# Final product and store one step later in a mixture-of-experts loop, with GpSimd and VectorE written out

**Profiler page.** How to read it: one execution, slowest core, us unless ns; L and a number is a source line. 1 busy time by engine, 2 the same in 40 slices (tenths; PEclk the granted TensorE clock), 3 DMA queues, 4 the chain that set the end, 5 groups by cost and what they waited for, 6 DMA issues and landing times. The chain is left out here.

```text
span 979.6 us, 11540 instructions
## 1 busy us (share of the span) xinstructions
PE 858.9 (88%) x3977; PEld 642.5 (66%) x3977; DVE 483.0 (49%) x677; ACT 370.1 (38%) x585; POOL 400.4 (41%) x436
## 2 busy tenths in 40 slices
PE   4999999999799999999995598878787888888883
PEld 3788889996566666688884565555555565555551
DVE  5651101113223444464446656666666666666662
ACT  6222111012233556530222255545545554445531
POOL 4511110000333656231101246666666666666552
PEclk8999999998556999999996599999999999999996
DMA  9211110159110000114937559878877788877610
GB/s 321 88 44 44 44 43 17 44 129 172 42 33 11 22 22 23 54 58 118 336 130 307 205 196 355 325 298 305 311 282 307 297 322 317 318 313 315 243 60 31
DMA packets 53435, 169.01 MB, mean 173 GB/s; under 512 B 18406, under 2 KB 28811, under 8 KB 44812
## 3 DMA queue, kind: packets, MB, share of 16 engines
q1 hardware_dynamic: 34956, 143.19, 40.7%
q0 software_dynamic: 18432, 25.21, 7.5%
HBM read 165.72 MB, written 44.58 MB: 215 GB/s over the span
## 5 line engine op out<-in xcount | busy, mean ns | idle before, releaser
L356 PE MATMUL bank<-gu_hi,xgT_hi 128*128 128x512 f32 x256 | 114.4, 447 | 56.0 <-DVE xgT_lo L1095 56.0
L1089 DVE TENSOR_TENSOR gu_lo<-gu_raw,gu_hi 128x2048 fp32r<-128x2048 f32 x64 | 145.9, 2283 | 3.6 <-ACT gu_hi L725 3.6
L1193 POOL TENSOR_TENSOR bm<-mask,bias_g 128x384 f32<-128x384 f32 x64 | 58.7, 931 | 169.8 <-DMA mask<-c_mask 119.0
L725 ACT ACTIVATE gu_hi<-gu_raw 128x2048 fp32r<-128x2048 f32 x64 | 122.3, 1915 | 0.0
L1580 PE MATMUL bank<-dn_raw,hidT 128*128 128x512 f32 x256 | 118.3, 606 | 2.8 <-ACT hidT L767 2.8
L356 PEld LDWEIGHTS bank<-gu_hi,xgT_hi 128*128 128x128 f32 x256 | 52.2, 204 | 89.7 <-issue 67.0
L357 PE MATMUL bank<-gu_lo,xgT_hi 128*128 128x512 f32 x256 | 106.5, 416 | 0.0
L358 PE MATMUL bank<-gu_hi,xgT_lo 128*128 128x512 f32 x256 | 106.4, 416 | 0.0
L1112 DVE SCALAR_TENSOR_TENSOR of<-yb,ss_y,g_fin 128x1024 f32<-128x1024 f32 x32 | 41.1, 1285 | 127.3 <-POOL ss_y L1259 127.3
L1262 POOL DMA_INDIRECT out<-of,idx_y x32 | 66.3, 2073 | 74.5 <-DVE of L1112 69.8
L1580 PEld LDWEIGHTS bank<-dn_raw,hidT 128*128 128x128 f32 x256 | 47.3, 194 | 50.7 <-issue 50.6
(11 more groups left out here) (213 smaller groups left out, 1661.2 us busy)
## 6 DMA issues: line engine op xcount, KB each, us to landing
gu_raw<-w_gu SPq DMA_DIRECT2D x32, 2048.0 KB
dn_raw<-w_dn SPq DMA_DIRECT2D x32, 1024.0 KB, 5.6
w_raw<-w_in SPq DMA_DIRECT2D x8, 1024.0 KB, 5.3
x_in<-x SPq DMA_DIRECT2D x8, 512.0 KB, 9.4
vk<-v_rows SPq DMA_DIRECT2D x32, 128.0 KB, 4.3
wo_raw<-w_out SPq DMA_DIRECT2D x16, 256.0 KB, 2.8
x_res<-x SPq DMA_DIRECT2D x16, 256.0 KB, 4.1
acc_rows<-h SPq DMA_DIRECT2D x8, 512.0 KB, 4.8
```

Of the source, the lines that this page charges most:

```text
L356: pe.matmul(dst, hi, rhi, start=first, stop=False)
L725: act.activation(gu_hi[h_at][:, 4 * j:4 * j + 4, :], gu_raw[r][:, 4 * j:4 * j + 4, :], ACT.Copy).then_inc(gu_hi_set, 1)
L1089: dve.tensor_tensor(gu_lo[r][:, 4 * j:4 * j + 4, :], gu_raw[r][:, 4 * j:4 * j + 4, :], gu_hi[h_at][:, 4 * j:4 * j + 4, :].bitcast(f32), AL ...
L1193: pool.tensor_tensor(bm[:, m % 3, :].rearrange("p (r w) -> p r w", w=KC), mask[:, q, :].rearrange("p (r w) -> p r w", w=KC), view, ALU.sub ...
```

**Old kernel.**

| | before |
|---|---|
| median of 3 runs | 979.9 us |
| profiled execution, own time | 981.89 us |
| its span | 979.6 us |
| TensorE busy | 858.9 us (88%) |
| VectorE busy | 483.0 us (49%) |
| ScalarE busy | 370.1 us (38%) |
| GpSimd busy | 400.4 us (41%) |

**Computes.**

```python
hn = rmsnorm(h, norm_moe)
# coarse top-1 over 4 groups, then top-2 of that group's 8 experts -> combine (1024 x 32)
y = 0
for e in range(32):
    hdn = silu(hn @ w_gate[e]) * (hn @ w_up[e])        # 1024 -> 256
    y = y + combine[:, e:e + 1] * (hdn @ w_down[e])    # 256 -> 1024
out = rmsnorm(h + y, norm_final)
```

**Patch.**

`finish` and the store of `of` act on expert n-3 instead of n-2 in step n; the root of expert n-2 is still computed in step n. Both leftovers come in the last step. VectorE's and GpSimd's first pass is written out as 33 steps with constant buffer numbers instead of 8 peeled steps around a hardware loop. In that pass the index columns and the weight are read straight from `slot_all`, and the copies `idx_x`, `idx_y` and `w_cur` are left out.

```diff
-        def expert_pass(eng, step, b):
+        def expert_pass(eng, step, b, written_out=False):
...
+            if written_out:
+                for l in range(NF + 1):
+                    peeled(l)
+                return
...
-            def accumulate(m, pm, km):
+            def accumulate(e, m, pm, km):
                 dve.wait_ge(dn_done, m + 1)
-                dve.wait_ge(w_set, m + 1)
+                if isinstance(m, int):
+                    weight = slot_all[:, e, 3:4].bitcast(f32)
+                else:
+                    dve.wait_ge(w_set, m + 1 - NF)
+                    weight = w_cur[:, pm:pm + 1]
                 dve.wait_ge(base_in[pm], 16 * (km + 1))
...
-                if l is None or l >= 2:
-                    finish(n - 2, ring(-2)[0], p, ring(-4))
+                if l is None or l >= 3:
+                    finish(n - 3, ring(-3)[0], (p + 1) % 2, ring(-5))
...
                 if l == NF:
-                    accumulate(n - 1, *ring(-1))
+                    accumulate(l - 1, n - 1, *ring(-1))
+                    finish(n - 2, ring(-2)[0], p, ring(-4))
                     finish(n - 1, ring(-1)[0], (p + 1) % 2, ring(-3))
...
             def gather(e2, n2, p2, k2):
-                pool.tensor_tensor(idx_x[:, p2, :], slot_all[:, e2, 0:1], zero_i[:], ALU.add).then_inc(idxx_set, 1)
-                pool.wait_ge(idxx_set, n2 + 1)
-                pool.sem_inc(idx_seen, 1)
-                pool.indirect_dma_start(xg[:, p2, :], None, hn_dram, bass.IndirectOffsetOnAxis(ap=idx_x[:, p2, :], axis=0),
+                if isinstance(n2, int):
+                    index = slot_all[:, e2, 0:1]
+                else:
...
+                pool.indirect_dma_start(xg[:, p2, :], None, hn_dram, bass.IndirectOffsetOnAxis(ap=index, axis=0),
...
             def fetch_base(e2, m, pm, km):
                 ge(pool, both_stored[pm], 32 * km)
                 ge(pool, fin_set, m - RING + 1)
                 pool.sem_inc(idx_seen, 1)
-                pool.tensor_tensor(idx_y[:, pm, :], slot_all[:, e2, 0:3], zero_i[:].broadcast_to([P, 3]), ALU.add).then_inc(idxy_set, 1)
-                pool.tensor_tensor(w_cur[:, pm:pm + 1], slot_all[:, e2, 3:4].bitcast(f32), zero_i[:].bitcast(f32), ALU.add).then_inc(w_set, 1)
-                pool.wait_ge(idxy_set, m + 1)
-                pool.sem_inc(idx_seen, 1)
...
-            def store_fin(m, pm, po):
+            def root(m, pm):
                 pool.wait_ge(acc_sq, m + 1)
...
                 pool.tensor_tensor(ss_y[:, pm:pm + 1], ss_y[:, pm:pm + 1], half_neg[:, 0:1], ALU.pow).then_inc(y_rs, 1)
+
+            def store_fin(e2, m, pm, po):
                 pool.wait_ge(fin_set, m + 1)
...
                 if l is None or l >= 2:
-                    store_acc(n - 2, ring(-2)[0])
-                    store_fin(n - 2, ring(-2)[0], p)
+                    store_acc(at_step(-2), n - 2, ring(-2)[0])
+                    root(n - 2, ring(-2)[0])
+                if l is None or l >= 3:
+                    store_fin(at_step(-3), n - 3, ring(-3)[0], (p + 1) % 2)
                 if l == NF:
-                    store_acc(n - 1, ring(-1)[0])
-                    store_fin(n - 1, ring(-1)[0], (p + 1) % 2)
+                    store_acc(at_step(-1), n - 1, ring(-1)[0])
+                    root(n - 1, ring(-1)[0])
+                    store_fin(at_step(-2), n - 2, ring(-2)[0], p)
+                    store_fin(at_step(-1), n - 1, ring(-1)[0], (p + 1) % 2)
...
-            all_blocks(pool, step, scatter_slots)
+            all_blocks(pool, step, scatter_slots, written_out=True)
```

More of the change, by code:

```diff
@@ L308, in build @@
             sem(n) for n in ("h_stored", "in_slot_f_set", "sel2_set", "table2_done", "table2_set"))
-        w_set = sem("w_set")
+        w_set, slots_read = sem("w_set"), sem("slots_read")
         acc_set, acc_sq, y_mid, y_rs, fin_set = (sem(n) for n in ("acc_set", "acc_sq", "y_mid", "y_rs", "fin_set"))
@@ L389, in expert_pass, with all_blocks @@
                 peeled(l)
-        def all_blocks(eng, step, before=None):
-            expert_pass(eng, step, 0)
+        def all_blocks(eng, step, before=None, written_out=False):
+            expert_pass(eng, step, 0, written_out)
             eng.wait_ge(most_set, 1)
@@ L548, in _ @@
                 with sp.Fori(1, BLOCKS) as b:
-                    sp.wait_ge(idxx_set, NF * b)
-                    sp.wait_ge(idxy_set, NF * b)
-                    sp.wait_ge(w_set, NF * b)
+                    sp.wait_ge(slots_read, b)
                     sp.dma_start(slot_all[:], slot_dram[bass.ds(b * NF * CAP, NF * CAP), :].rearrange("(e s) b -> s e b", s=CAP))\
@@ L1104, in accumulate @@
                     part = yb[:, pm, 512 * half:512 * half + 512]
-                    last = dve.scalar_tensor_tensor(part, bank[5 + half][:, :], w_cur[:, pm:pm + 1], part, ALU.mult, ALU.add)
+                    last = dve.scalar_tensor_tensor(part, bank[5 + half][:, :], weight, part, ALU.mult, ALU.add)
                 last.then_inc(acc_set, 1)
@@ L1126, in step @@
                     slots_finished()
+                    dve.wait_ge(table2_set, 3)
                     dve.wait_ge(gfin_in, 16)
                 if l is None or l >= 2:
-                    accumulate(n - 2, *ring(-2))
+                    accumulate(None if l is None else l - 2, n - 2, *ring(-2))
                 if more:
                     gu_lo_half(ring(1)[0], (p + 1) % 2, 0, n + 1)
-                if l is None or l >= 2:
-                    finish(n - 2, ring(-2)[0], p, ring(-4))
+                if l is None or l >= 3:
+                    finish(n - 3, ring(-3)[0], (p + 1) % 2, ring(-5))
                 if more:
@@ L1137, in step @@
                 if l == NF:
-                    accumulate(n - 1, *ring(-1))
+                    accumulate(l - 1, n - 1, *ring(-1))
+                    finish(n - 2, ring(-2)[0], p, ring(-4))
                     finish(n - 1, ring(-1)[0], (p + 1) % 2, ring(-3))
-            all_blocks(dve, step, place_all)
+            all_blocks(dve, step, place_all, written_out=True)
         @block.gpsimd
@@ L1226, in gather, with row_index @@
             def gather(e2, n2, p2, k2):
-                pool.tensor_tensor(idx_x[:, p2, :], slot_all[:, e2, 0:1], zero_i[:], ALU.add).then_inc(idxx_set, 1)
-                pool.wait_ge(idxx_set, n2 + 1)
-                pool.sem_inc(idx_seen, 1)
-                pool.indirect_dma_start(xg[:, p2, :], None, hn_dram, bass.IndirectOffsetOnAxis(ap=idx_x[:, p2, :], axis=0),
+                if isinstance(n2, int):
+                    index = slot_all[:, e2, 0:1]
+                else:
+                    index = idx_x[:, p2, :]
+                    pool.tensor_tensor(index, slot_all[:, e2, 0:1], zero_i[:], ALU.add).then_inc(idxx_set, 1)
+                    pool.wait_ge(idxx_set, n2 + 1 - NF)
+                    pool.sem_inc(idx_seen, 1)
+                pool.indirect_dma_start(xg[:, p2, :], None, hn_dram, bass.IndirectOffsetOnAxis(ap=index, axis=0),
                                         bounds_check=T - 1, oob_is_err=False).then_inc(xg_in[p2], 16)
+            def row_index(e2, pm, i):
+                return slot_all[:, e2, i:i + 1] if isinstance(e2, int) else idx_y[:, pm, i:i + 1]
             def fetch_base(e2, m, pm, km):
@@ L1238, in fetch_base, with store_acc @@
                 pool.sem_inc(idx_seen, 1)
-                pool.tensor_tensor(idx_y[:, pm, :], slot_all[:, e2, 0:3], zero_i[:].broadcast_to([P, 3]), ALU.add).then_inc(idxy_set, 1)
-                pool.tensor_tensor(w_cur[:, pm:pm + 1], slot_all[:, e2, 3:4].bitcast(f32), zero_i[:].bitcast(f32), ALU.add).then_inc(w_set, 1)
-                pool.wait_ge(idxy_set, m + 1)
-                pool.sem_inc(idx_seen, 1)
-                pool.indirect_dma_start(yb[:, pm, :], None, acc_dram, bass.IndirectOffsetOnAxis(ap=idx_y[:, pm, 0:1], axis=0),
+                if not isinstance(m, int):
+                    pool.tensor_tensor(idx_y[:, pm, :], slot_all[:, e2, 0:3], zero_i[:].broadcast_to([P, 3]), ALU.add).then_inc(idxy_set, 1)
+                    pool.tensor_tensor(w_cur[:, pm:pm + 1], slot_all[:, e2, 3:4].bitcast(f32), zero_i[:].bitcast(f32), ALU.add).then_inc(w_set, 1)
+                    pool.wait_ge(idxy_set, m + 1 - NF)
+                    pool.sem_inc(idx_seen, 1)
+                    e2 = None
+                pool.indirect_dma_start(yb[:, pm, :], None, acc_dram, bass.IndirectOffsetOnAxis(ap=row_index(e2, pm, 0), axis=0),
                                         bounds_check=T - 1, oob_is_err=False).then_inc(base_in[pm], 16)
-            def store_acc(m, pm):
+            def store_acc(e2, m, pm):
                 pool.wait_ge(acc_set, m + 1)
                 pool.sem_inc(idx_seen, 1)
-                pool.indirect_dma_start(acc_dram, bass.IndirectOffsetOnAxis(ap=idx_y[:, pm, 1:2], axis=0), yb[:, pm, :], None,
+                pool.indirect_dma_start(acc_dram, bass.IndirectOffsetOnAxis(ap=row_index(e2, pm, 1), axis=0), yb[:, pm, :], None,
```

(23 more changed lines are left out.)

**Forecast.** A ring between GpSimd and VectorE, not TensorE, was taken to bound the expert loop; 979.9 - 39 (shorter steps) + 3 (longer end) = 944 us, 8 times in 10 between 920 and 970.

**Outcome.** The edit cost 1.5% of the run time.

The changed kernel takes 998.49 us (median of 10 runs, 988.35 to 1021.42); the kernel before, run beside it, 979.9 us. The ratio is 1.0152, 95% interval 1.0106 to 1.0198: slower by 1.5%, where 944 us were forecast. Executions of a kernel fall into a faster and a slower state: medians here are over all runs, ratios with their intervals over those of the faster state alone. The profiled execution took 1010.15 us and its span is 1007.8 us. In it the attention stage, whose code is the same, ended 26.7 us later than before, at a granted TensorE clock of 0.50 between 300 and 350 us where the kernel before had 0.88.

What follows compares the result with a forecast made beforehand.

Steps and rivals of the forecast that it cites:

- forecast gain of 39 us: Expert loop: a period shorter by 1.4 us in each of some 28 steps saves 39 us.
- GpSimd and VectorE bound the loop, not TensorE: Expert loop before the change: a ring between GpSimd and VectorE sets the 12.8 us period, not TensorE.
- VectorE's wait for the root and GpSimd's wait for `of` leave the step: Each loop step: VectorE's 4.2 us wait for the root and GpSimd's 2.3 us wait for `of` go.
- TensorE alone would need about 10.8 us a step: Expert loop: without its 2.0 us wait for `xgT_lo`, TensorE needs 10.8 of the 12.8 us a step.
- 6 to 8 us for a loaded store: GpSimd's ring in the loop: the final store takes 6 to 8 us to land before the `yb` fetch.
- likeliest period of 11.4 us: Expert loop after the change: likeliest step time 11.4 us, with GpSimd's own ring at 10.5 to 12.5 us.
- The mechanism: GpSimd in step n: the `yb` fetch waits until expert n-4's final store, issued last in step n-1, has landed.
- The other term: GpSimd's ring behind the landing: fetch, sum store and root take an estimated 4.5 us a step.
- the strongest way to the other side: Loop: store lands in 8.5 us or more, GpSimd's ring is 13 us, time 985 us; no chance of its own.
- The end, forecast as 3 us longer: Behind the last sum: two products and two final stores make the end about 3 us longer.

**Why the prediction was wrong.**

**The main cause.** The forecast gain of 39 us did not come, because the shift put the final store (of the normalised row `of`) of expert n-4 right ahead of GpSimd's fetch into the same `yb` buffer. The fetch waits on a semaphore that counts both of the expert's stores, though only the sum store reads that buffer. In 280 us of the loop GpSimd stood 94.3 us in that wait. With the two stores counted apart, so that the fetch waits for the sum store alone and VectorE's reuse of an `of` buffer for the final store alone, and the order of the loop kept, its 32 steps took 371.4 us where three traces with the wait have 403.0, 411.6 and 412.4 us (before the change: 408.1). That kernel took 957.0 us, the kernel before beside it 982.0.

**Why it became slower, and not only no faster.** The second profile of the changed kernel ends 11.6 us later than that of the kernel before. Of these, 5.4 us lie behind the last sum, mostly because GpSimd there waits for all stores of the pass. With these waits moved into a branch that is not taken, the ratio to the kernel before was 1.0006 (0.9948 to 1.0065), no slowdown clear of noise. The other 3.4 us in the steps and 2.8 us ahead of the loop are less than the two traces of the changed kernel differ by in their steps (403.0 and 411.6 us), and no cause is shown for them.

**That GpSimd and VectorE bound the loop, not TensorE: right.** With the shift taken back and the rest of the change kept, GpSimd's index copies were away, TensorE's work was the same, and the kernel took 0.9713 of the time before (0.9665 to 0.9762).

**That VectorE's wait for the root and GpSimd's wait for `of` leave the step: half right.** In 280 us of the loop GpSimd's wait for `of` went from 49.6 us to nothing, and TensorE's for `xgT_lo` fell from 43.4 to 10.0 us. But VectorE's wait for the root only fell from 93.0 to 53.0 us, which fits a root that a late GpSimd computes late in any step; no run tested this by itself.

**That TensorE alone would need about 10.8 us a step: too high.** With the two stores counted on separate semaphores there are stretches of 10.04 us a step, at full granted clock and with the DMA engines busy 94% of the time. It was never the limit in the changed kernel.

**"With 6 to 8 us for a loaded store" and a likeliest period of 11.4 us: the step that failed.** The mechanism was named, the size of its term was not. The sum was the store's landing, about 6.9 us at the likeliest, and 4.5 us for fetch, sum store and root behind it. The landing was bounded by a fetch in the loop (7.9 us) and by the last store on quiet queues (5.6 us), and put between them. In the changed kernel a mean of 9.4 us passed from the start of a final store to the start of the fetch that waits for it (20 turns; 9.3 us in a second trace, 21 turns), and over 8.5 us in half of the turns. Nearly all of it is the landing: in one turn it was 8.34 of 9.23 us. The wait lasted up to 15.7 us. Once the weights were loaded, a final store landed in 4.1 us. The other term was sized rather well: 4.1 us against 4.5. Together they make 13.5 and 13.4 us a turn in that stretch, where the kernel before had 12.8 and 11.4 was forecast. The steps behind the last weight load are shorter, so over all 32 experts a step took 403.0 / 32 = 12.6 us and 411.6 / 32 = 12.9 us, against 408.1 / 32 = 12.75 us before, and the forecast saving of 39 us was about nothing. What was written as the strongest way to the other side, a landing of 8.5 us or more and a ring of 13 us, is what happened; the 985 us that it gave are still below the time measured, for the end was longer than forecast too.

**Why the landing is long.** Taking away 0.9 of 3.1 MB of weights a step lowered the mean time from a final store to the next fetch from 9.4 and 9.3 us to 7.3 us, and the steps from 403.0 and 411.6 us to 374.6 us, with the wait still in the code. So the weight stream is one part of the landing; whether GpSimd's own earlier transfers are another was not tested. The Trainium skill, "DMA: Bandwidth & Descriptors", section "Issuing engines are not separate DMA queues", says that transfers started by GpSimd and by SyncE run on the same 16 engines and interleave; this run agrees, in that fewer bytes loaded by SyncE let GpSimd's stores land sooner.

**The end, forecast as 3 us longer since two products and two final stores stand behind the last sum: 5.4 us in the second profile, and for another reason.** From the last sum to the last store it grew by 0.5 us only (6.35 to 6.9). The rest, 4.9 us, lies behind the last store: the change also makes GpSimd wait for all stores of the pass before it loads the count of the fullest expert and branches, so in the program's order both stand behind the landing. With those waits moved into the branch that is not taken, the last store lay 6.2 us from the end instead of 10.2 to 10.5. The forecast has no term for them.

**The two halves apart.** The shift alone made the kernel slower, 1.0273 (1.0216 to 1.0330); the rest of the change without it (the written-out code, the reads in place and the waits at the end) made it faster, 0.9713 (0.9665 to 0.9762). Both together gave 1.0152. The shift did not just fail to help, it used up all that shorter GpSimd work had gained.

**What stays open.** With separate semaphores the step still has a mean of 11.6 us, 1.6 above its best stretches of 10.04, with TensorE waiting for gathered rows (27.4 us in 280) and GpSimd for sum stores (26.5 us). Whether the index in place changes the length of a landing was not measured by itself.

**What to carry to other kernels.**

When work is moved one step later to break a wait, list every semaphore that the moved work increments, and ask who waits for it next and how much later that is now; a semaphore that counts two transfers makes each waiter wait for the later one. A transfer's landing time under load belongs in the sum with its own measured number: here the same form of store landed in 4.1 us on quiet queues, and beside the weight stream the fetch that waited for it started 9.4 us after it on average. A value from another transfer is no bound on it, and nor is a median over the few transfers that have a landing time: over 5 of 21 it was 10.4 us in one trace of this kernel and 7.5 us in another, with the same mean time to the fetch. Where one engine issues stores, fetches and short computations in one order, a wait for a landing holds up all of them.

**What the runs showed of the hardware.**

On the chain of waits of the first trace of the changed kernel the landing of one form of indirect store varied from 4.4 to 17.2 us within one execution. The experts' token counts differ, so part of that may be the number of rows; the run with less weight traffic shows that the weight loads are another part.

A GpSimd operation on 128 values took 2.24 us instead of 0.19 when it started just behind a large VectorE subtraction, and it ended with it (761.29 + 2.28 = 763.57, 761.38 + 2.24 = 763.62):

```profile
761.29 2.28 DVE L1091 TENSOR_TENSOR gu_lo<-gu_raw,gu_hi 128x2048 fp32r<-128x2048 f32 x1
761.38 2.24 POOL L1275 TENSOR_SCALAR ss_y<-ss_y 128x1 f32<-128x1 f32 x1
```

The Trainium skill, "SBUF — State Buffer", section "SBUF: two separate sides", says that VectorE with two SBUF inputs and a GpSimd operation that reads SBUF share a port pair that one of them holds for its whole instruction; these two rows agree. GpSimd's issue of an indirect store was longer in the same way. In the kernel before, one that started at 768.68 beside such a subtraction (767.68 + 2.28 = 769.96) took 2.21 us, and the last one, with VectorE idle, 1.05 us. In the changed kernel the one at 764.55, beside the product that makes `of` (764.30 + 1.29 = 765.59), took 1.96 us. Each of the two ended 0.9 us after VectorE's operation.

The last tile of the same attention code was started at 407.0 us in the trace of the kernel before and at 433.7 us in the first trace of the changed one: the granted clock stayed at 0.50, the lower of TensorE's two levels, throughout 300 to 350 us, where it was 0.88 on average before. The second trace of the changed kernel had 0.87 there and 408.6 us. A profile of this kernel must therefore be read from the start of the loop on, not by its span.
